# Where the output projection starts, when the residual is loaded, and half a feed-forward tile inside the second norm

## The chip, the core and the metric

The kernel runs on one core of one Trainium2 chip. The metric is the device time of one execution in microseconds (us); lower is better. Engines are named as in the profile: PE is TensorE's matmul, PEld its weight load, DVE is VectorE, ACT is ScalarE, POOL is GpSimd, and SP (SPq) is the queue from which nearly all transfers are issued.

## What is computed

One layer of a hybrid decoder in fp32 for 512 prompt tokens and 8 sequences of 8 new tokens (576 tokens together), model width 2048.

```python
q, kv, gate, z, xbc, dt = split(rmsnorm(x, ln_mix_pre) @ w_in)
A = sparse_attention(q, kv, gate)          # compressed + selected + window branches, 1024 columns
B = grouped_rmsnorm(ssd(xbc, dt) * silu(z))  # state space branch, 1024 columns
x = x + rmsnorm([A | B] @ w_out, ln_mix_post)
h = rmsnorm(x, ln_ffn_pre)
x = x + rmsnorm((gelu(causal_dwconv3(h @ w_gate)) * (h @ w_up)) @ w_down, ln_ffn_post)
```

## The kernel before

Every large product takes three matmuls: both operands are split into a high part and the rest (`w_hi`, `w_lo`, `hT_hi`, `hT_lo`), and hi x hi, lo x hi and hi x lo are summed in PSUM. A weight **unit** is 128 x 512 values. SP loads it into one of four slots (`w_raw`), ACT copies it to `w_hi` (function `hi`), POOL subtracts it into `w_lo` (function `lo`), and PE uses it in 24 matmuls of 288 columns. `hi(u)` waits until PE is through with unit u-2, since `w_hi` and `w_lo` have two slots each; the load of unit u waits for `lo` of unit u-4. Units are counted through the whole kernel: `U_OUT` is the first of the output projection (64 units, four column blocks c of sixteen units k), `U_FFN` the first of the feed-forward part (43 tiles of 128 features, eight units each: four for the gate, four for up), `U_DOWN` the first of the down projection.

Each engine has one program and runs it in order; semaphores tie them together. `join` drains an engine, counts up `phase` and waits for all four engines. The stages that the change touches, in order of time:

- **Compressed branch** (stage 3). For x in 0..9 PE does `hidden(x)` (48 matmuls with the pair transposes of the next x in between) and `second(x-1)`. DVE also normalises the rows of B here (`z_normed`, L1199), in `zs`, by tokens. Its end is `join(3)`.
- **Prompt attention** (stage 5). 32 steps S: DVE takes the row minimum (`scores_min`), ACT the exponential (`probs_exp`), DVE and POOL normalise, PE transposes two steps later (`p_transposes`, L2019) and multiplies with V three steps later (`p_values`, L2040, L2044). ACT copies the transposes out of PSUM (`probs_T_out`, L917). The finished heads go to `mixA` (`prompt_out`, L690), which counts `P_o`. The third probability buffer `scp[2]` shares its place with `w_hi`. Its end is `join(5)`.
- **Mix.** After `join(5)` ACT copies the eight attention columns of the mix into `hT_hi` (L931), DVE subtracts them into `hT_lo` (L1373); PE transposes B (L2067, 40 transposes), and ACT and DVE split the transposes from PSUM (L936, L1378). PE waits for all of it and then begins the projection.
- **Output projection** (L2081). At the end of a column block ACT squares each of the four output tiles (L666) and DVE scales it out of PSUM (L1391, `y_evac`) and adds its square up (L1396), in turn for each tile. At (c, k) = (0, 8) SP issues the four loads of the residual `x2T` (1152 KB each, L556), one behind the other; between units SP also copies a 1 MB window cache from DRAM to DRAM (L550, every eighth unit).
- **First norm.** PE adds up the squares (`square_sums`, L2091), DVE and ACT make the inverse root, PE spreads it over the rows (`rs_rows2`, L2099).
- **Residual and the first gate half.** For the sixteen columns k: DVE multiplies into PSUM (L1405) and adds to `x2T` (L1406); ACT scales the sum twice (L967, L968), POOL subtracts (L1593); PE transposes it (L2119) for ACT to copy out as rows (L954, L955), and multiplies column k of tile 0's gate half.
- **Second norm.** PE transposes the convolution's parameters (few_T 7), computes the up half of tile 0, sums the squares that ACT and DVE made meanwhile (L961, L1411), and spreads the inverse root. DVE copies the parameters (L1419) and then computes tile 0.
- **Feed-forward loop.** PE, ACT and DVE loop over tiles 1..42 (DVE from 0). The gate half lies in PSUM banks 0 and 1, the up half in 2 and 3. DVE scales the gate half out (`g_ready`), convolves, ACT takes the GELU, DVE scales the up half and multiplies.

## Time and profile before

| | |
|---|---|
| three runs | 3276.62, 3278.22 and 3296.93 us, median 3278.22 |
| span of the profiled execution | 3289.3 us |
| PE busy | 3105.5 us, 94% of the span |
| DVE, ACT, POOL busy | 34% each |
| mean granted TensorE clock | 0.963 of full speed |

The profile is one execution, 11.1 us (0.34%) above the median of the runs. A row of the timeline gives the start, the duration, engine, line, operation and tiles; in square brackets stands the idle time of the engine before it and what ended it. The chain of waits is followed back from the last instruction. PEclk is the granted clock: 1.00 is 2.4 GHz, 0.50 is 1.2 GHz.

### The profile page before, as it was taken

What the parts mean: (1) busy time and instruction counts of PE and PEld (TensorE: products, weight loads), DVE (VectorE), ACT (ScalarE), POOL (GpSimd) and SP (SyncE); (2) the same over time, 40 slices, a digit from 0 to 9 for tenths busy, and PEclk for the clock granted to TensorE, in tenths of its full rate; (3) what the DMA queues carried; (4) which work ended last, traced back from release to release, by engine and by line L of the source; (5) the groups of instructions that cost most, each with busy time, mean ns of one, the idle gap of its engine ahead of it and who ended that gap; (6) DMA issues with size and microseconds to landing.
All of it is one profiled execution on the core that took longest, in us unless ns stands there. A gap on an engine that the chain in (4) does not pass through costs nothing.

```text
span 3289.3 us, 56785 instructions
## 1 busy us (share of the span) xinstructions
PE 3105.5 (94%) x21865; PEld 2864.8 (87%) x21865; DVE 1104.5 (34%) x1862; ACT 1118.1 (34%) x2060; POOL 1121.8 (34%) x911
## 2 busy tenths in 40 slices
PE   8999998998797887998899999999999999999998
PEld 7999776767675555998899999999999999999997
DVE  3154100027333565013433232323333234444344
ACT  4222221225233366223533333333333333333333
POOL 2444333224000022334444434434434434343332
PEclk9999999968898899999999999999999999999999
DMA  6333223231544300432322222222222222222233
GB/s 186 83 82 81 76 74 109 56 88 39 102 118 135 55 1 15 158 129 89 101 80 83 83 81 82 83 81 81 83 83 80 83 76 80 80 83 77 77 122 114
DMA packets 385734, 285.25 MB, mean 87 GB/s; under 512 B 95549, under 2 KB 321949, under 8 KB 384270
## 3 DMA queue, kind: packets, MB, share of 16 engines
q1 hardware_dynamic: 382152, 275.50, 29.7%
q10 hardware_dynamic: 3472, 8.26, 0.7%
q8 instruction: 72, 1.18, 0.1%
q14 instruction: 38, 0.31, 0.0%
HBM read 259.98 MB, written 31.97 MB: 89 GB/s over the span
## 4 chain that ended last, share of the span: by engine, by line
PE 71%; issue 14%; POOL 5%; ACT 4%; DVE 4%; SPq 1%; POOLq 0%; DMA 0%; DVEq 0%; ACTq 0%
PE ps L2162 17%; PE ps L1634 11%; PE ps L1636 11%; PE ps L1635 11%; PE ps L2081 5%; POOL w_lo L1508 5%; PE ps L1615 1%; PE ps L2040 1%; ACT scores_p L906 1%; PE ps L1957 1%; PE ps L1694 1%; PE ps L2006 1%; PE ps L1695 1%; PE ps L1696 1%; SPq L524 1%
## 5 line engine op out<-in xcount | busy, mean ns | idle before, releaser
L1580 POOL TENSOR_TENSOR w_lo<-w_raw,w_hi 128x512 fp32r<-128x512 f32 x572 | 738.6, 1292 | 1156.0 <-ACT w_hi L998 656.6
L1634 PE MATMUL ps<-hT_hi,w_hi 128*128 128x288 f32 x3520 | 1047.2, 297 | 3.4 <-DVE ffn_xr L1435 2.8
L1635 PE MATMUL ps<-hT_lo,w_hi 128*128 128x288 f32 x3520 | 1040.2, 296 | 0.0
L1636 PE MATMUL ps<-hT_hi,w_lo 128*128 128x288 f32 x3520 | 1036.7, 295 | 0.0
L1634 PEld LDWEIGHTS ps<-hT_hi,w_hi 128*128 128x128 f32 x3520 | 661.3, 188 | 5.1 <-POOL w_lo L1580 3.0
L1636 PEld LDWEIGHTS ps<-hT_hi,w_lo 128*128 128x128 f32 x3520 | 664.4, 189 | 0.0
L1635 PEld LDWEIGHTS ps<-hT_lo,w_hi 128*128 128x128 f32 x3520 | 662.4, 188 | 0.0
L998 ACT ACTIVATE w_hi<-w_raw 128x512 fp32r<-128x512 f32 x336 | 213.6, 636 | 716.4 <-PE ps L1636 716.4
L1508 POOL TENSOR_TENSOR w_lo<-w_raw,w_hi 128x512 fp32r<-128x512 f32 x176 | 233.3, 1326 | 396.8 <-ACT w_hi L701 396.8
L701 ACT ACTIVATE w_hi<-w_raw 128x512 fp32r<-128x512 f32 x250 | 158.2, 634 | 617.1 <-PE ps L1636 215.3
L684 DVE TENSOR_TENSOR act_lo<-ffn_act_T,act_hi 128x576 fp32r<-128x576 f32 x172 | 220.2, 1281 | 328.6 <-ACT act_hi L677 328.6
L2162 PE MATMUL ps<-act_hi,w_hi 128*128 128x288 f32 x1376 | 296.6, 298 | 15.4 <-DVE ffn_out_T L1460 10.7
L2162 PE MATMUL ps<-act_lo,w_hi 128*128 128x288 f32 x1376 | 296.2, 297 | 0.0
L2162 PE MATMUL ps<-act_hi,w_lo 128*128 128x288 f32 x1376 | 296.2, 297 | 0.0
L2162 PEld LDWEIGHTS ps<-act_hi,w_hi 128*128 128x128 f32 x1376 | 223.8, 191 | 16.2 <-issue 16.2
L675 ACT ACTIVATE w_hi<-w_raw 128x512 fp32r<-128x512 f32 x172 | 109.0, 634 | 356.4 <-PE ps L2162 349.4
L2162 PEld LDWEIGHTS ps<-act_lo,w_hi 128*128 128x128 f32 x1376 | 223.9, 191 | 0.0
L2162 PEld LDWEIGHTS ps<-act_hi,w_lo 128*128 128x128 f32 x1376 | 223.7, 191 | 0.0
L1694 PE MATMUL ps<-w_hi,hT_hi 128*128 128x512 f32 (+1 forms) x400 | 158.3, 396 | 16.5 <-POOL w_lo L1508 9.6
L1695 PE MATMUL ps<-w_hi,hT_lo 128*128 128x512 f32 (+1 forms) x400 | 157.1, 393 | 0.0
L1696 PE MATMUL ps<-w_lo,hT_hi 128*128 128x512 f32 (+1 forms) x400 | 155.9, 390 | 0.0
L1448 DVE TENSOR_TENSOR ffn_act_T<-ps,rs_rows_sb 128x576 f32 x43 | 32.6, 758 | 297.3 <-PE ps L1636 297.3
(370 smaller groups left out, 3885.1 us busy)
## 6 DMA issues: line engine op xcount, KB each, us to landing
w_raw<-in_ffn_w_gate SPq DMA_DIRECT2D x172, 256.0 KB, 2.8
w_raw<-in_ffn_w_up SPq DMA_DIRECT2D x172, 256.0 KB, 2.8
w_raw<-in_ffn_w_down SPq DMA_DIRECT2D x172, 256.0 KB, 2.6
w_raw<-in_w_in SPq DMA_DIRECT2D x144, 256.0 KB, 2.7
w_raw<-in_w_out SPq DMA_DIRECT2D x64, 256.0 KB, 2.8
w_raw<-in_w_in SPq DMA_DIRECT2D x64, 128.0 KB, 2.7
cmp_rows<-in_cache_kv SPq DMA_DIRECT2D x64, 128.0 KB, 3.1
kv_rows<-in_cache_kv SPq DMA_DIRECT2D x32, 256.0 KB
```

Source lines behind the costliest of these rows:

```text
L684: dve.tensor_tensor(a_lo[:, v % 2, :], src, a_hi[:, v % 2, :].bitcast(F32), ALU.subtract).then_inc(alo_done, 1)
L998: act.activation(w_hi[:, j % 2, :], w_raw[:, (U_FFN + j) % 4, :], ACT.Copy).then_inc(hi_done, 1)
L1508: pool.tensor_tensor(w_lo[:, j % 2, :], w_raw[:, j, :], w_hi[:, j % 2, :].bitcast(F32), ALU.subtract).then_inc(lo_done, 1)
L1580: pool.tensor_tensor(w_lo[:, u % 2, :], w_raw[:, u % 4, :], w_hi[:, u % 2, :].bitcast(F32), ALU.subtract).then_inc(lo_done, 1)
L1634: pe.matmul(o, W[0], X[0], start=(k == 0), stop=False)
L1635: pe.matmul(o, W[0], X[1], start=False, stop=False)
L1636: i = pe.matmul(o, W[1], X[0], start=False, stop=(k == KT - 1))
L1694: pe.matmul(o, X[0], W[0], start=(k == 0), stop=False)
L1695: pe.matmul(o, X[1], W[0], start=False, stop=False)
L1696: i = pe.matmul(o, X[0], W[1], start=False, stop=last_)
L2081: m = pe.matmul(ps[:, 2 * f + h, 0:HALF], W[wt], mix[:, k, HALF * h:HALF * h + HALF], start=(k == 0 and x == 0), stop=False, skip_group_ch ...
L2162: m = pe.matmul(ps[:, 2 * f + h, 0:HALF], W[wt], act_[:, v % 2, HALF * h:HALF * h + HALF], start=(k == 0 and x == 0), stop=False, skip_gro ...
```

## The change

1. **Transposing B.** PE transposes `zs` tile by tile in the compressed branch (`z_transposes`, after x = 3, 5, 7, 9 and after `join(3)`), ACT copies each tile back in place (`z_in_place`). DVE counts its `z_normed`.
2. **Start of the projection.** `join(5)` becomes a counting without a wait. In the last probability step (S = 31) ACT makes `hi` of the first two units and `mix_hi` of columns 0 to 3; after the attention it makes the others, three ahead of each `hi` for k = 2 to 5. DVE subtracts column 0 before the last `prompt_out`, the others after it. PE waits for `mix_lo` of column k before unit k, and for the last two heads (`P_o` 16) only before the fourth output tile, whose PSUM banks they hold. `scp[2]` moves away from `w_hi`.
3. **Residual loads.** One of the four at each of (0, 8), (1, 0), (1, 8), (2, 0).
4. **End of a column block.** DVE scales all four tiles out first and adds their squares after that; in the last block the order is tile 0, the sums 0 to 2, tiles 3, 1, 2.
5. **Residual.** The product goes to SBUF (`x2m`), not to PSUM. PE transposes the parameters at k = 3, DVE copies them ahead of k = 6.
6. **Second norm.** Tile 1 is taken out of the loops. PE computes its four gate units in banks 4 and 5: one ahead of the sum of squares, one ahead of the spreading, two after it; then it waits for DVE's `up_done` and computes the up half. ACT makes `hi` of units 8 and 9 of the feed-forward part between the squares.

Semaphores were merged as well (`masks_set` and `hb_ready` into `cmp_set`, `inv2` and `rs2` into `inv_ready` and `rs_ready`), which shifts counts in many waits; these lines are left out below.

```diff
@@ SP, output projection
-                    if c == 0 and k == 8:
+                    if (c, k) == (0, 8):
                         sp.wait_ge(phase, 24)
                         sp.wait_ge(xT_stored, 64)
-                        for j in range(4):
-                            sp.dma_start(x2T[:, 4 * j:4 * j + 4, :], dram(xTd, ...)).then_inc(ld_x, 16)
                         sp.wait_ge(out_stored, 208)
+                    if (c, k) in ((0, 8), (1, 0), (1, 8), (2, 0)):
+                        j = 2 * c + k // 8 - 1
+                        sp.dma_start(x2T[:, 4 * j:4 * j + 4, :], dram(xTd, ...)).then_inc(ld_x, 16)
@@ new functions, ACT and DVE
+        def z_in_place(act, t):
+            act.wait_ge(xT_ready, KT + t + 1)
+            if t < 4:
+                act.activation(zs[:, t, :], ps[:, 6:8, :].rearrange("p b c -> p (b c)"), ACT.Copy).then_inc(zT_evac, 1)
+            else:
+                act.activation(zs[:, 4, 0:512], ps[:, 2, :], ACT.Copy).then_inc(zT_evac, 1)
+        def mix_hi(act, k):
+            if k < 8:
+                act.activation(hT_hi[:, k, :], mixA[:, k, :], ACT.Copy).then_inc(ms_hi, 1)
+            else:
+                act.activation(hT_hi[:, k, 0:NP].rearrange("p (t c) -> p t c", t=4), zT4[:, :, k - 8, :], ACT.Copy)
+                act.activation(hT_hi[:, k, NP:TOK], zT5[:, k - 8, :], ACT.Copy).then_inc(ms_hi, 1)
+        def mix_lo(dve, k):
+            dve.wait_ge(ms_hi, k + 1)
...
@@ ACT, end of the attention
-            join(act, 5)
-            for k in range(8):
-                act.activation(hT_hi[:, k, :], mixA[:, k, :], ACT.Copy).then_inc(ms_hi, 1)
...
+                if S == NSTEP - 1:
+                    hi(U_OUT)
+                    hi(U_OUT + 1)
+                    act.wait_ge(P_o, 8)
+                    for k in range(4):
+                        mix_hi(act, k)
+            act.sem_inc(phase, 1)
+            act.wait_ge(P_o, 16)
+            act.wait_ge(zT_evac, 5)
             for c in range(4):
                 for k in range(KT):
-                    hi(U_OUT + KT * c + k)
+                    if c == 0 and 2 <= k < 6:
+                        for m in range(3 * k - 2, 3 * k + 1):
+                            mix_hi(act, m)
+                    if c or k >= 2:
+                        hi(U_OUT + KT * c + k)
@@ ACT, second norm
-            for k in range(8, KT):
+            for k in range(8, 12):
                 x2_square(k)
+            hi(U_FFN + 8)
+            for k in range(12, KT):
+                x2_square(k)
+            hi(U_FFN + 9)
...
-            with act.Fori(1, FT) as f:
+            for j in range(2, 5):
+                hi(U_FFN + 8 + j)
+            gelu(1)
+            for j in range(5, 8):
+                hi(U_FFN + 8 + j)
+            with act.Fori(2, FT) as f:
@@ DVE, attention and projection
+                    if S == NSTEP + 3:
+                        dve.wait_ge(P_pv, NSTEP)
+                        mix_lo(dve, 0)
                     prompt_out(dve, (S - 7) // 4)
-            join(dve, 5)
...
             for c in range(4):
-                for f in range(4):
+                for f in ((0, 3, 1, 2) if c == 3 else range(4)):
+                    if f == 3 and c == 3:
+                        for h in range(3):
+                            mix_square_add(c, h)
                     m = 4 * c + f
                     dve.wait_ge(sq_ready, m + 1)
                     dve.tensor_scalar(halves(mo[:, m, :]), ps[:, 2 * f:2 * f + 2, 0:HALF], ...).then_inc(y_evac, 1)
-                    ... (copy or add of msq[:, f, :] into msa)
+                if c < 3:
+                    for f in range(4):
+                        mix_square_add(c, f)
@@ DVE, residual
+                if k == 6:
+                    ffn_params()
-                ch(dve.tensor_tensor(ps[:, 4:6, 0:HALF], halves(mo[:, k, :]), halves(flat(6)), ALU.mult))
-                dve.tensor_tensor(halves(x2T[:, k, :]), halves(x2T[:, k, :]), ps[:, 4:6, 0:HALF], ALU.add).then_inc(x2_ready, 1)
+                ch(dve.tensor_tensor(x2m[:], mo[:, k, :], flat(6), ALU.mult))
+                dve.tensor_tensor(x2T[:, k, :], x2T[:, k, :], x2m[:], ALU.add).then_inc(x2_ready, 1)
@@ PE, compressed branch
+            def z_transposes(t):
+                t0, n = TILES[t]
+                pe.wait_ge(z_done, 20 + 4 * (t + 1))
+                ...
+                for k in range(8):
+                    o = ps[:, 6 + k // 4, 128 * (k % 4):128 * (k % 4) + n] if t < 4 else ps[:, 2, n * k:n * k + n]
+                    i = pe.transpose(o, zs[0:n, t, 128 * k:128 * k + 128], ident[0:n, 0:n])
+                i.then_inc(xT_ready, 1)
             for x in range(CX):
                 hidden(x)
                 if x:
                     second(x - 1)
+                if x >= 3 and x % 2:
+                    z_transposes(x // 2 - 1)
             second(CX - 1)
             join(pe, 3)
+            z_transposes(4)
@@ PE, projection
-            join(pe, 5)
-            for e in range(2 * NTT):
-                ... (40 transposes of zs)
-            pe.wait_ge(hT_lo_done, KT + 2 * NTT)
-            pe.wait_ge(ms_lo, 8)
+            pe.sem_inc(phase, 1)
             for c in range(4):
                 for k in range(KT):
                     pe.wait_ge(lo_done, u + 1)
+                    if c == 0:
+                        pe.wait_ge(ms_lo, k + 1)
                     for f in range(4):
+                        if k == 0 and c == 0 and f == 3:
+                            pe.wait_ge(P_o, 16)
@@ PE, residual and second norm
+                if k == 3:
+                    ffn_params_T()
...
-            (11 transposes of the parameters)
             pe.wait_ge(x2s_ready, KT)
             feat_tile(2, U_FFN + 4)
+            gate_unit(0)
             pe.wait_ge(sq_added, 31)
             square_sums(0, [xsa[:]])
+            gate_unit(1)
             rs_rows2(3)
-            with pe.Fori(1, FT) as f:
+            gate_unit(2)
+            gate_unit(3)
+            pe.wait_ge(up_done, 1)
+            feat_tile(2, U_FFN + 12)
+            with pe.Fori(2, FT) as f:
```

## Rows read from the trace of the kernel before

**Rows 1.** Page, part 4: the chain that ended last, by engine.
```profile
PE 71%; issue 14%; POOL 5%; ACT 4%; DVE 4%; SPq 1%; POOLq 0%; DMA 0%; DVEq 0%; ACTq 0%
```

**Rows 2.** Timeline, end of the attention to the first matmul of the projection.
```profile
1300.62 1.41 DVE L690 COPY mix_attn<-ps 64x512 f32<-64x512 f32 x2 [8.67 <-PE ps L2044]
...
1302.13 3.71 PE L2067 MATMUL ps<-con,zs 128*128 128x128 f32 x32 [1.56 <-DVEq L191]
...
1313.96 0.85 PE L2081 MATMUL ps<-hT_hi,w_hi 128*128 128x288 f32 x2 [3.79 <-DVE hT_lo L1378]
```

**Rows 3.** Timeline of ACT around the start of the projection and the residual loads.
```profile
1302.11 4.71 ACT L931 ACTIVATE hT_hi<-mix_attn 128x576 fp32r<-128x576 f32 x8 [5.21 <-DVEq L191]
...
1318.85 0.64 ACT L701 ACTIVATE w_hi<-w_raw 128x512 fp32r<-128x512 f32 x1 [6.56 <-PE ps L2081]
...
1346.23 1.29 ACT L701 ACTIVATE w_hi<-w_raw 128x512 fp32r<-128x512 f32 x2 [7.55 <-DMA w_raw<-in_w_out]
1353.09 0.63 ACT L701 ACTIVATE w_hi<-w_raw 128x512 fp32r<-128x512 f32 x1 [5.57 <-PE ps L2081]
```

**Rows 4.** Stretches of 2 us: PE, PEld, DVE, ACT, POOL busy, PEclk, DMA, GB/s.
```profile
1348.00:1350.00 2.00, 1.74 (x7) 1.74 (x8) 0.00 (x0) 0.00 (x0) 1.44 (x2) 0.50 0.29 94
```

**Rows 5.** Timeline of PE in the attention's last transposes.
```profile
1290.54 0.92 PE L2019 MATMUL ps<-con,scores_p 128*128 128x128 f32 x6 [1.24 <-ACT pT_prompt L917]
```

**Rows 6.** Chain of waits, first two changes of the column block.
```profile
1376.15 46.67 PE ps L2081 x348
...
1429.16 5.86 PE ps L2081 x42
```

**Rows 7.** Timeline of DVE and POOL at the second of these changes.
```profile
1426.49 1.28 POOL L1580 TENSOR_TENSOR w_lo<-w_raw,w_hi 128x512 fp32r<-128x512 f32 x1 [2.38 <-ACT w_hi L701]
...
1427.05 1.33 DVE L1396 TENSOR_TENSOR mix_square_sums<-mix_square_sums,mix_squares 128x576 f32<-128x576 f32 x1
```

**Rows 8.** Timeline of PE in the first norm.
```profile
1534.45 0.38 PE L2091 MATMUL ps<-con,mix_square_sums 128*128 128x1 f32 x2 [1.50 <-DVE mix_square_sums L1396]
...
1537.60 2.07 PE L1615 MATMUL ps<-con 128*128 128x512 f32 x2
```

**Rows 9.** Timeline of four engines in the residual loop, and the parameter copies behind it.
```profile
1553.86 0.74 PE L2119 MATMUL ps<-con,x_T 128*128 128x128 f32 x5
...
1555.14 1.42 POOL L1593 TENSOR_TENSOR hT_lo<-x_scaled,hT_hi 128x576 fp32r<-128x576 f32 x1 [0.80 <-ACT hT_hi L968]
...
1555.50 0.75 DVE L1406 TENSOR_TENSOR x_T<-x_T,ps 128x576 f32<-128x576 f32 x1
...
1556.11 0.78 ACT L967 ACTIVATE x_scaled<-x_T,small 128x576 f32<-128x576 f32 x1
...
1558.08 0.79 ACT L967 ACTIVATE x_scaled<-x_T,small 128x576 f32<-128x576 f32 x1
...
1597.32 1.69 DVE L1419 COPY ffn_params_T<-ps 128x120 f32<-128x120 f32 x11
```

**Rows 10.** Timeline of ACT and PE from the up half of tile 0 into the loop.
```profile
1579.73 0.63 ACT L701 ACTIVATE w_hi<-w_raw 128x512 fp32r<-128x512 f32 x1 [1.02 <-PE ps L1636]
...
1584.02 0.64 ACT L701 ACTIVATE w_hi<-w_raw 128x512 fp32r<-128x512 f32 x1 [1.35 <-PE ps L1636]
...
1597.46 2.17 PE L2091 MATMUL ps<-con,x_square_sums 128*128 128x1 f32 x10 [3.94 <-DVE x_square_sums L1411]
1600.40 2.69 PE L2099 MATMUL ps<-con,small 128*128 128x128 f32 x10 [0.77 <-ACT small L984]
1605.91 0.60 PE L1634 MATMUL ps<-hT_hi,w_hi 128*128 128x288 f32 x1 [2.82 <-DVE ffn_xr L1435]
...
1611.46 0.63 ACT L998 ACTIVATE w_hi<-w_raw 128x512 fp32r<-128x512 f32 x1 [1.64 <-PE ps L1636]
...
1637.06 0.64 ACT L998 ACTIVATE w_hi<-w_raw 128x512 fp32r<-128x512 f32 x1 [0.47 <-PE ps L1636]
```

**Rows 11.** Waits of PE in the compressed branch, 838 to 965 us: total, times, longest.
```profile
PE ps L1851 <- DVE pairs_T_lo L1205: 3.3, 5, 0.8
```

More of the change, by code:

```diff
@@ L328, in build @@
         KTp = at("K_T_prompt", [128, 2, 2, 512], XF)
-        scp = [at(f"scores_p{i}", [128, 4, 512], RA + 49152 + 8192 * i if i < 2 else RW + 8192) for i in range(3)]
+        scp = [at(f"scores_p{i}", [128, 4, 512], RA + 49152 + 8192 * i if i < 2 else XF + 11520) for i in range(3)]
         ld_TT, kp_mm, kp_evac = sem("ld_TT"), sem("kp_mm"), sem("kp_evac")
@@ L1391, in _, with ffn_params @@
                     dve.tensor_scalar(halves(mo[:, m, :]), ps[:, 2 * f:2 * f + 2, 0:HALF], gains[:, 16 + m:17 + m], None, ALU.mult).then_inc(y_evac, 1)
-                    if m == 0:
-                        dve.tensor_copy(msa[:], msq[:, f, :]).then_inc(sq_added, 1)
-                    elif m < 15:
-                        dve.wait_ge(sq_added, m)
-                        dve.tensor_tensor(msa[:], msa[:], msq[:, f, :], ALU.add).then_inc(sq_added, 1)
+                if c < 3:
+                    for f in range(4):
+                        mix_square_add(c, f)
+            def ffn_params():
+                dve.wait_ge(few_T, 7)
+                for bank, blocks, j0, j1 in ((4, 4, 0, 6), (5, 4, 6, FB - 1), (5, 3, FB - 1, FB)):
+                    jj = j0 % 6
+                    src = ps[:, bank, 80 * jj:80 * (jj + j1 - j0)].rearrange("p (j b r) -> p b j r", b=4, r=20)
+                    for b in range(blocks):
+                        dve.tensor_copy(fwT[:, FB * b + j0:FB * b + j1, :], src[:, b])
             dve.wait_ge(sum3_ready, 1)
@@ L1426, in _, with ffn_tile @@
             dve.sem_inc(phase, 1)
-            with dve.Fori(0, FT) as f:
+            def ffn_tile(f, b):
                 P = lambda m: fwT[:, bass.ds(f, 1), m:m + 1].rearrange("p a c -> p (a c)")
@@ L1452, in _ @@
                 dve.wait_ge(f_ch, f * 4 + 4)
+            ffn_tile(0, 0)
+            ffn_tile(1, 4)
+            with dve.Fori(2, FT) as f:
+                ffn_tile(f, 0)
             join(dve, 7)
@@ L1572, in _ @@
                                        ALU.mult, ALU.mult).then_inc(P_q, 1)
-            join(pool, 5)
+            pool.sem_inc(phase, 1)
             def lo_loop(u0, turns):
@@ L2120, in x2_transposes, with ffn_params_T @@
                 i.then_inc(xT_ready, 1)
+            def ffn_params_T():
+                pe.wait_ge(ld_cw, 48 + 12 * 16)
+                for j in range(FB):
+                    m = 80 if j < FT - 3 * FB else 60
+                    i = pe.transpose(ps[:, 4 + j // 6, 80 * (j % 6):80 * (j % 6) + m], fwst[0:m, 128 * j:128 * j + 128], ident[0:m, 0:m])
+                i.then_inc(few_T, 1)
             x2_transposes(0)
```

130 lines of the change are left out of this document (65 added, 65 removed).

## The prediction

> **What bounds the kernel now.** I read the page first: the chain that ended last is PE's for 71%, and most of its "issue" is PE too [rows 1]. So a change pays where PE stands still, or runs at half clock after standing still. I then listed PE's waits, followed the timeline engine by engine through each stretch that the diff touches, and took the granted clock there from the stretches of 2 us. In the dense parts one unit takes 3.20 us: one turn of the feed-forward loop, eight units, is 1637.06 - 1611.46 = 25.60 us [rows 10]. Nothing in the change makes a unit cheaper. What it can win are five places, all between 1300 and 1634 us.
>
> **1. Attention to projection.** The attention ends at 1300.6, where DVE's last `prompt_out` begins. PE then does 32 transposes for 3.71 us, waits, and starts the projection at 1313.96 [rows 2]. The first unit runs at half clock: ACT's third `hi`, which waits for its end, comes at 1318.85 [rows 3], so it took some 4.7 us and not 3.20. Afterwards, with the transposes gone, PE waits only for the subtraction of column 0, 0.7 us (a DVE add of this size needs 0.6 us behind its obstacle [rows 7]), and unit 0 ends at 1300.6 + 0.7 + 3.2 = 1304.5. `P_o` 16 comes 1.41 us after that subtraction [rows 2], which is before the fourth tile of unit 0 needs it (2.4 us in). Against 1318.7 that saves 14.1 us.
>
> Part of it is given back. The two `hi` and four `mix_hi` stand on ACT ahead of the last two steps' copies out of PSUM. They cost 2 x 0.64 + 4 x 4.71/8 = 3.6 us [rows 3], and PE waits for exactly these copies already: 1.24 us [rows 5]. So the attention's tail slips by 3.6 us. PE's pause there becomes 4.9 us. A pause of 3.8 us ahead of 1313.96 [rows 2] was followed by that slow unit 0, and the one behind the residual loads by matmuls at 0.50, which is 1.2 GHz [rows 4]. What such a spell cost: 1.5 us in unit 0, 2.2 us in the first loop unit (1605.91 to 1611.4 [rows 10]), and 0.5 us after the residual loads (below). I take 1.2. Net gain **9.3 us**; bounds 14.1 - 3.6 - 2.2 = 8.3 and 10.5. ACT's further `mix_hi` (three in 1.8 to 2.4 us, plus 0.64) stay inside a unit, and DVE's too.
>
> **2. Residual loads.** ACT waited 7.55 us for a weight behind the four loads instead of the usual 3.20 - 0.64 = 2.56, and the next two units took 6.86 instead of 6.40: 5.0 + 0.46 = 5.45 us [rows 3]. A weight is asked for four units ahead of its use, 12.8 us; four loads in front of it overran that by 5.0. One load is a quarter of that transfer, so it hides. The last three pass 8, 16 and 24 weight loads on SP; DVE wants them only after the first norm, 32 units or 100 us behind the last. Gain **5.4 us**; at worst it comes back at each load (a rival).
>
> **3. Ends of column blocks.** Tile 3 of the next block starts at 1376.15 and 1429.16, 53.01 us apart [rows 6], and 16 units are 51.2: 1.81 us lost, three times. The last scaling stands behind a square add, which takes 1.33 us since POOL's `w_lo` runs from 1426.49 to 1427.77 [rows 7]. With all scalings first (a DVE pass of this size out of PSUM takes 0.75 [rows 9]) tile 3 is free before PE has done tiles 0 to 2 (2.4 us). Gain **5.4 us**; bounds 4.4 and 5.4.
>
> **4. First norm.** PE's filler matmuls end 1.50 us ahead of the sums of squares, and those can then start at once. They run mostly at full clock, some 2.3 us and not 3.15 (1534.45 to 1537.60; ten of them cold take 2.17) [rows 8, 10]. Gain **2.3 us**; bounds 1.5 (no warmer than before) and 4.4 (the clock holds through the spreading, whose cold length is about double).
>
> **5. Residual loop: a loss.** `ffn_params` waits for PE's eleven parameter transposes. They cost 1584.02 - 1579.73 - 3.20 = 1.1 us [rows 10] and now stand behind the transposes of k = 4, at 1553.86 [rows 9], so they end near 1555.5. The copies, 1.69 us [rows 9], and then product and sum of k = 6 (0.79 us each) follow: 1558.8. ACT wants k = 6 at 1556.11 [rows 9]. ACT bounds this loop and doesn't catch up: -2.7 us. Besides, the sum of the residual now has two inputs in SBUF. The DVE add of that kind was held until POOL's instruction ended, 1.33 us for 0.6 of work [rows 7]; with one input in PSUM it takes 0.75 while POOL works beside it. In this loop POOL works 1.42 us of the 1558.08 - 1556.11 = 2.0 that ACT needs for a column [rows 9], so DVE's pair, 0.75 + 1.33 and its waits, comes to some 2.2 against ACT's 2.0: 10 columns x 0.2 = 2.0. Together **-4.6 us**; bounds -2.7 (the add stays hidden) and -2.7 - 10 x 0.58 = -8.5 (it shows whole).
>
> The Trainium skill, page "SBUF — State Buffer", section "Who interferes with whom", says that a DVE instruction with two SBUF inputs contends with a GpSimd one that reads SBUF, and that the loser blocks for a whole instruction. The row of the square add, 1.33 us, agrees, but it alone doesn't say whether the residual's add is of that kind; the rule does. By the rule this part is -4.6; without it -2.7, and the total 1.9 us better.
>
> **6. Second norm.** Count from 1579.7, the end of tile 0's gate half [rows 10]. Before: parameters, up half, a pause of 3.94 us for DVE's adds, the sums 2.17, the spreading 2.69, 2.82 us of waiting for DVE, a slow first unit to 1611.4, seven more: 1633.8, or 54.1 us. After: up half 12.8; gate unit 0 to 16.0 (its `hi` stands behind twelve squares on ACT and its `lo` is done near 11.6); adds done near 17.2 (before 17.7; 1.1 earlier without the parameters, 0.6 later by two more `lo` of POOL); sums at full clock 1.1, to 18.3; unit 1 to 21.5; spreading 1.35, to 22.9; units 2 and 3 to 29.3. Meanwhile DVE copies the spread rows, scales tile 0 out (2.8 us, 1603.1 to 1605.9), convolves (estimate 3.1, four steps) and scales the up half (0.8): 29.6. Then the up half of tile 1, to 42.4. Gain **11.7 us**; bounds 9.5 (DVE or ACT 2 us later) and 12.4.
>
> **7. Transposes of B, earlier.** 32 transposes take 3.71 us [rows 2]; with the short tile 4.8 us move into the compressed branch. PE waits there five times for DVE, 3.3 us together [rows 11], at just the places where the transposes go. What is left: 3 x 0.3 (0.93 for eight, less a wait of 0.66), 0.5 at the last x, 0.6 after `join(3)`, where the small transposes come later. ACT's copies back (four of 1024 columns, by L931 about 1.1 us each) fall into PE's next `hidden`, some 9 us during which ACT only copies pairs. **-2.0 us**; bounds 0 and -4.8.
>
> Peeling a tile, the merged semaphores and the counting in place of `join(5)` add no work that PE waits for; they are covered by its 25.60 us turns.
>
> **Sum.** 9.3 + 5.4 + 5.4 + 2.3 - 4.6 + 11.7 - 2.0 = 27.5 us. Against the profiled span, 3289.3, that makes 3261.8. That execution lies 11.1 us above the median, so I take the difference over to the median: 3278.2 - 27.5 = **3250.7**, or 0.84% less; with the parts' errors not all on one side, 3245.5 to 3257.
>
> **Rivals.**
> - *All of it is hidden.* The clock holds in the tail and in the first norm, the adds and the transposes stay covered: 10.5 + 5.4 + 5.4 + 4.4 - 2.7 + 12.4 - 0.6 = 34.8, **3243.4**. For it: PE does some work in both pauses. Against: the three pauses near 4 us that I priced were all followed by slow matmuls.
> - *Each residual load stalls by itself.* If one load holds the queue as long as four did, part 2 becomes -3 x 5.4 instead of +5.4: 27.5 - 21.8 = 5.7, **3272.5**. For it: weights, the 1 MB window copies and the loads share one queue. Against: the window copies, which stand between the units elsewhere too, leave no wait of PE in the list of its waits.
> - *The residual loop gets bound by DVE and POOL* (-8.5), and the two handoffs of part 6 slip (9.5): 27.5 - 3.9 - 2.2 = 21.4, **3256.8**.
> - *Slower than before: the loop's turn.* Taking tile 1 out shifts where DVE, ACT and POOL stand against PE when the loop begins. Were some hand-over late by x in every turn, 41 turns cost 41x; from x = 0.67 us on the gain is gone, and at 1.0 us the kernel takes 3250.7 + 41 = **3291.7**. Against: the turn is PE's own 192 matmuls, and ACT's `hi` waits for PE with 0.47 us to spare at its tightest place [rows 10].
>
> **How the numbers follow.** My forecast, with all that lies between 3245.5 and 3257 (the third rival at its end), has 0.74; all hidden 0.13; each load stalls 0.08; a slower turn 0.05. The predicted time is the forecast's, 3251. The range 3243 to 3262 holds the forecast, most of the first rival and half-way cases of the second, about 0.85. About 1% (32.8 us) is what a measurement of this kernel can tell from no change. Faster by more needs the first rival: 0.13. Slower by more: 0.04, the last rival nearly whole. The rest is within 1%: 0.83.
>
> **What the profile will show.** Right: no PE transposes of `zs` after the attention; PE's first L2081-like matmul within 1.5 us of its last product with V; ACT's copies in the tail 3.6 us later; no 7.55 us wait of ACT for a weight; changes of block 51.2 us apart; a pause of ACT of 2 to 3 us at k = 6 of the residual; the up half of tile 1 ending 42 us after tile 0's gate half; turns of 25.60. I am wrong if weights come late after a residual load, if ACT's or DVE's wait for one another takes the place of PE's pause in the second norm, or if the compressed branch grows by more than 5 us.

## The result and the profile after

| | kernel before | changed kernel |
|---|---|---|
| median, ten runs each | 3286.0 us (3271.84 to 3296.93) | 3262.3 us (3252.72 to 3280.06) |
| ratio | | 0.9937, 95% interval 0.9917 to 0.9957 |
| span of the profiled execution | 3289.3 us | 3260.4 us |

The change makes the kernel 0.63% faster, by 20.7 us of 3286 (14 to 27), which is within 1%. The time lies 0.3 us above the upper end of my range, 3262, and 11 us above the predicted 3251. The three runs that I was shown of the kernel before, median 3278.22, lay low: ten runs have 3286.0, and later sets of 13, 17 and 11 runs 3287.6, 3290.6 and 3290.4.

Spans of the two profiles differ by 28.9 us, more than the medians do, so I cut both at the same instructions. Each row of this table ends where the next begins; the instants are starts or ends of rows of the timeline. "Again" are further profiles of the same two kernels (first experiment).

| stretch, us | before | again | after | again | third |
|---|---|---|---|---|---|
| start to first transposes of the cache rows | 844.6 | 846.8 | 846.6 | 846.5 | 841.4 |
| compressed branch, to the attention's first scores | 269.4 | 269.4 | 269.4 | 270.0 | 269.4 |
| attention, to ACT's last exponential | 176.1 | 175.9 | 175.8 | 176.8 | 175.9 |
| to the end of the projection's first unit | 28.7 | 28.9 | 20.4 | 20.9 | 20.4 |
| rest of the projection | 212.4 | 209.1 | 201.5 | 201.5 | 201.5 |
| to the first transposes of the residual | 12.4 | 12.4 | 7.8 | 9.1 | 7.8 |
| to the end of the gate half of tile 0 | 36.1 | 36.1 | 40.8 | 40.8 | 41.6 |
| to the end of the up half of tile 1 | 54.1 | 54.1 | 47.2 | 47.2 | 47.1 |
| to the down projection (41 turns) | 1054.2 | 1054.2 | 1054.2 | 1054.2 | 1054.2 |
| down projection | 565.5 | 566.5 | 560.8 | 567.5 | 567.1 |
| to the end | 35.8 | 34.7 | 35.8 | 35.8 | 35.8 |

The stretches of the change repeat from profile to profile within about a microsecond, except two that are discussed below. Their means differ by 8.2 + 9.2 + 4.2 - 5.0 + 6.9 = 23.5 us, less 0.2 in the compressed branch: **23.3 us**. In the first pair alone they make 26.0; the other 2.9 us between the two spans lie in stretches that the change does not touch, the down projection above all.

The page, part 4, of the changed kernel (the chain that ended last, by engine; compare [rows 1]): the chain is PE's as before.

```profile
PE 73%; issue 13%; POOL 5%; ACT 3%; DVE 3%; SPq 2%; POOLq 0%; DVEq 0%; DMA 0%; ACTq 0%
```

The timeline of ACT and then PE from the attention's last copies into the projection, changed kernel (compare [rows 2, 5]):

```profile
1291.80 1.13 ACT L731 ACTIVATE w_hi<-w_raw 128x512 fp32r<-128x512 f32 x2
1292.84 2.39 ACT L683 ACTIVATE hT_hi<-mix_attn 128x576 fp32r<-128x576 f32 x4
1295.13 0.83 ACT L950 ACTIVATE pT_prompt<-ps 128x384 f32<-128x384 f32 x2
...
1295.65 1.54 PE L2099 MATMUL ps<-con,scores_p 128*128 128x128 f32 x6 [4.57 <-ACT pT_prompt L950]
...
1307.43 0.43 PE L2124 MATMUL ps<-pcT_prompt,v_cmp 31*64 31x128 f32 x4
1308.82 0.51 PE L2155 MATMUL ps<-hT_hi,w_hi 128*128 128x288 f32 x2 [0.95 <-DVE hT_lo L692]
```

PE waits 4.57 us for ACT's copies behind the six new ones, where it waited 1.24 before [rows 5]. But the projection starts 0.95 us behind the attention, not 13.4. The clock in between, from the stretches of 2 us (columns as in [rows 4]), is 0.50, which is 1.2 GHz:

```profile
1296.00:1298.00 2.00, 2.00 (x12) 1.28 (x12) 0.00 (x0) 1.18 (x3) 0.82 (x1) 0.50 1.39 450
...
1300.00:1302.00 2.00, 2.00 (x12) 1.57 (x8) 0.00 (x0) 0.60 (x1) 0.00 (x0) 0.51 0.31 116
```

In the projection that wait is the only one left in the list of PE's waits (total, times, longest); the one behind the residual loads [rows 3, 4] and those at the block ends [rows 6, 7] are gone:

```profile
PE ps L2155 <- DVE hT_lo L692: 1.0, 1, 1.0
```

The timeline of the first norm (PE; compare [rows 8]), the residual (ACT and DVE; [rows 9]) and the second norm (ACT, DVE, PE; [rows 10]):

```profile
1517.43 0.26 PE L2165 MATMUL ps<-con,mix_squares 128*64 128x1 f32 x2
1517.61 1.13 PE L1679 MATMUL ps<-con 128*128 128x512 f32 x2
1518.58 1.42 PE L2173 MATMUL ps<-con,small 128*128 128x128 f32 x10
...
1532.63 0.77 ACT L1005 ACTIVATE hT_hi<-x_T,small 128x576 fp32r<-128x576 f32 x1
...
1537.13 0.78 ACT L1004 ACTIVATE x_scaled<-x_T,small 128x576 f32<-128x576 f32 x1 [1.57 <-DVE x_T L1471]
...
1533.95 1.70 DVE L1458 COPY ffn_params_T<-ps 128x120 f32<-128x120 f32 x11 [3.00 <-PE ps L2201]
...
1562.39 0.63 ACT L731 ACTIVATE w_hi<-w_raw 128x512 fp32r<-128x512 f32 x1 [1.02 <-PE ps L1700]
...
1564.81 16.43 DVE L1476 TENSOR_TENSOR x_square_sums<-x_square_sums,x_squares 128x576 f32<-128x576 f32 x15
...
1581.30 1.67 PE L2165 MATMUL ps<-con,x_square_sums 128*128 128x1 f32 x10 [2.35 <-DVE x_square_sums L1476]
...
1588.77 1.41 PE L2173 MATMUL ps<-con,small 128*128 128x128 f32 x10
...
1609.60 0.64 ACT L1044 ACTIVATE w_hi<-w_raw 128x512 fp32r<-128x512 f32 x1 [2.56 <-PE ps L1700]
```

The first norm runs warm. ACT stands at column 6 for DVE, which copies parameters. In the second norm PE waits 2.35 us for DVE's sixteenth square; then the sums take 1.67 us, and the gate unit between them and the spreading takes until 1588.77, about 5.8 us. The stretches of 2 us there say why:

```profile
1582.00:1584.00 2.00, 2.00 (x10) 1.97 (x10) 0.41 (x3) 0.52 (x2) 0.00 (x0) 0.50 0.03 9
1584.00:1586.00 2.00, 2.00 (x10) 2.00 (x10) 0.00 (x0) 0.26 (x1) 1.27 (x1) 0.50 0.00 0
1586.00:1588.00 2.00, 2.00 (x10) 2.00 (x10) 0.00 (x0) 0.00 (x0) 0.00 (x0) 0.50 0.46 130
```

PE is busy all the time, with ten products in 2 us instead of seventeen. The up half of tile 1 ends 1609.60 - 1562.39 = 47.2 us after the gate half of tile 0; I had said 42.4.

### The profile page after: what moved, and what is told of

It is laid out like the page before. It is cut to its first block, busy times and chain, and to the rows that moved or that the text cites. A ratio compares the mean times of both kernels' runs of the same rounds, so it can differ in the third digit from the quotient of the medians.

```text
span 3260.4 us, 56706 instructions
## 1 busy us (share of the span) xinstructions
PE 3097.8 (95%) x21865; PEld 2859.7 (88%) x21865; DVE 1093.2 (34%) x1868; ACT 1011.3 (31%) x1988; POOL 1128.3 (35%) x911
## 4 chain that ended last, share of the span: by engine, by line
PE 73%; issue 13%; POOL 5%; ACT 3%; DVE 3%; SPq 2%; POOLq 0%; DVEq 0%; DMA 0%; ACTq 0%
PE ps L2255 17%; PE ps L1698 11%; PE ps L1700 11%; PE ps L1699 11%; PE ps L2155 6%; POOL w_lo L1572 5%; SPq L527 1%; PE ps L1679 1%; PE ps L2120 1%; ACT scores_p L939 1%; PE ps L2037 1%; PE ps L1758 1%; PE ps L1759 1%; PE ps L2086 1%; PE ps L1760 1%
## 5 line engine op out<-in xcount | busy, mean ns | idle before, releaser
L2255 PE MATMUL ps<-act_hi,w_hi 128*128 128x288 f32 x1376 | 295.0, 296 | 15.4 <-DVE ffn_out_T L1524 10.7
L1492 DVE TENSOR_TENSOR ffn_xr<-ps,rs_rows_sb 128x288 f32<-128x288 f32 x43 | 19.6, 457 | 393.2 <-PE ps L1700 393.2
```

What stands on the lines that cost most here:

```text
L2255: m = pe.matmul(ps[:, 2 * f + h, 0:HALF], W[wt], act_[:, v % 2, HALF * h:HALF * h + HALF], start=(k == 0 and x == 0), stop=False, skip_gro ...
```

## Experiments

**Both kernels again.** No edit.

> The changed kernel again, unedited, timed beside the kernel before. Theory A (my steps were nearly right, and only the base was off: 3278.2 was the median of three runs of a kernel whose ten runs have the median 3286.0): the stretches between the same instructions repeat the first profile of the changed kernel within 1 us each, about 26 us better than before in the stretches that the change touches, and the ratio comes out near 1 - 26/3286 = 0.992. Theory B (the gain is really smaller, about 20 us, and the first profile flatters it): the ratio stays near 0.9937 and some stretch that the change does not touch is longer than before in both profiles, by 5 us or more.

> The kernel before again, for a second profile. Theory A (whole runs differ by where the clock happens to fall after the same short pauses, as at the block changes of the down projection, and not in the stretches of the change): the stretches that the change touches repeat the first profile within 1 us, and the difference of the spans lies in stretches with a granted clock below 1.00 that the change leaves alone. Theory B: the stretches of the change themselves differ by several us from one profile to the other, so that 26 us is partly chance.

> The changed kernel once more, on the same chip as its repaired version. If the stretches tell the whole story, its ratio to the kernel before is 0.993 +- 0.002 (23 us of 3287), and the repaired version lies 14 us below it.

The changed kernel had ratios of 0.9936 (0.9908 to 0.9965) and 0.9937 (0.9913 to 0.9962), with medians of 3267.0 and 3265.9 us against 3287.6 and 3290.6. The profiles are the columns "again" and "third". The two profiles of the kernel before agree within 0.2 us in each stretch of the change but the rest of the projection, 212.4 and 209.1. The stretches of the change give 23.3 us, 0.71%, inside each of the three intervals; the ratios themselves say 20.7. So the 26 us of theory A were 3 too many, since the first profile of before has the dearer stall (next paragraph). Theory B's extra length in an untouched stretch is not there in a fixed place: the down projection took 560.8 us in one profile of the changed kernel and 567.5 in the next, and the work ahead of the compressed branch 836.9 to 846.8 over all profiles. In these profiles the larger differences in work that nobody changed lie there. For whole runs the mean granted clock goes with the time: in the set of 13 runs of the kernel before it is 0.959 and 0.960 in the two longest (3307.8 and 3302.2 us) and 0.970 or 0.971 in the three shortest (3269.1 to 3271.5).

The timeline of ACT in the second profile of the kernel before, at the residual loads, against 7.55 us in [rows 3]:

```profile
1346.30 1.27 ACT L701 ACTIVATE w_hi<-w_raw 128x512 fp32r<-128x512 f32 x2 [5.52 <-DMA w_raw<-in_w_out]
```

The same four loads cost 5.4 us in one execution and 209.1 - 201.5 - 5.4 = 2.2 in the other.

**Parts 3 and 4 undone.**

```diff
-                    if (c, k) in ((0, 8), (1, 0), (1, 8), (2, 0)):
-                        j = 2 * c + k // 8 - 1
+                    for j in range(4 if (c, k) == (0, 8) else 0):
@@ DVE, block ends
-                for f in ((0, 3, 1, 2) if c == 3 else range(4)):
+                for f in range(4):
...
-                if c < 3:
-                    for f in range(4):
-                        mix_square_add(c, f)
+                    if m < 15:
+                        mix_square_add(c, f)
```

> The changed kernel with parts 3 and 4 of the change undone: the four residual loads one behind the other at (0, 8), and in every column block the scaling and the adding of squares in turn, tile by tile. From the end of the first unit to the end of the projection: 212.4 and 209.1 us before, 201.5 in both profiles of the changed kernel. Theory A (three stalls of 1.81 us at the block ends and one behind the loads, whose size differs from run to run, 2 to 5.5 us): 201.5 + 5.4 + 2 to 5.5 = 209 to 212.5, the stall behind the loads at one place between units 8 and 14. Rival (part of the gain came from the earlier start, which shifted the loads against the window copies): 207 or less. The first norm, from the last product of the projection to the first transposes of the residual, goes from 7.8 to 9.1 back to 12.4.

The rest of the projection took 209.8 us. The timeline of ACT and the list of PE's waits of this kernel:

```profile
1331.01 1.28 ACT L730 ACTIVATE w_hi<-w_raw 128x512 fp32r<-128x512 f32 x2 [6.21 <-DMA w_raw<-in_w_out]
```

```profile
PE ps L2150 <- DVE mix_out_T L1443: 3.7, 5, 1.2
PE ps L2150 <- POOL w_lo L1639: 2.6, 1, 2.6
```

One stall behind the loads, 209.8 - 201.5 - 5.4 = 2.9 us, and those at the block ends: theory A. Cut unit by unit, only four of these 63 differ from 3.20 us: the tenth of the first block by 2.8 and the first one of each later block by 1.8. In the two profiles of the kernel before it is the same four, with 5.4 and 2.1 in the first place. The first norm took 11.0 us, not 12.4.

**Tail: ACT's six copies spread over earlier steps.**

```diff
-                if S == NSTEP - 1:
-                    hi(U_OUT)
-                    hi(U_OUT + 1)
-                    act.wait_ge(P_o, 8)
-                    for k in range(4):
-                        mix_hi(act, k)
+                if S == 24:
+                    act.wait_ge(P_o, 8)
+                if 24 <= S < 28:
+                    mix_hi(act, S - 24)
+                if 28 <= S < 30:
+                    hi(U_OUT + S - 28)
```

> The changed kernel with ACT's four column copies and two weight copies taken from behind the last probability step and put one at a time behind the steps S = 24 to 29, where ACT then waits 1.7 to 2.7 us for PE's transposes anyway. Theory A (the tail's slip is these six copies standing in front of the copies that PE waits for, 3.5 us, and PE's half clock after its 4.6 us pause, 2 us): from ACT's last exponential to the end of the first projection unit 20.5 us becomes 15 us, PE's longest pause there falls to about 1.2 us and the clock stays at 1.00. Rival (the slip is ACT's and DVE's contention or the order of the last steps, and the copies only show it): the stretch stays at 19 us or more, or the steps S = 24 to 29 grow by the 3.5 us.

The timeline of ACT and PE in this kernel:

```profile
1242.90 0.67 ACT L683 ACTIVATE hT_hi<-mix_attn 128x576 fp32r<-128x576 f32 x1
...
1275.23 0.61 ACT L731 ACTIVATE w_hi<-w_raw 128x512 fp32r<-128x512 f32 x1
...
1287.57 0.92 PE L2099 MATMUL ps<-con,scores_p 128*128 128x128 f32 x6 [1.23 <-ACT pT_prompt L950]
...
1298.55 0.50 PE L2155 MATMUL ps<-hT_hi,w_hi 128*128 128x288 f32 x2 [0.95 <-DVE hT_lo L692]
```

From the last exponential (1287.14) to the end of the first unit (1302.08) 14.9 us instead of 20.4; PE's pause is back at 1.23, the clock at 1.00, and the steps before took 176.5 us against 175.8 to 176.8. Theory A. The slip was 5.5 us: some 3.5 of copies (PE's pause shrank by 3.3) and 2.0 of half clock. About 0.7 us of it goes back in the attention. The steps S = 24 to 29 took 38.5 us here and 34.1 in the first profile of the changed kernel, but 10.2 us of the 38.5 ran at half clock and none of the 34.1; the earlier steps had that much less of it, and over all 32 steps, from the first exponential to the last, both profiles have 13.7 us at half clock and take 175.6 and 174.9 us.

**Second norm: filler products in PE's pause.**

```diff
             gate_unit(0)
+            keep_busy(7, 5)
             pe.wait_ge(sq_added, 31)
```

> The changed kernel with five filler products of 512 columns on PE (0.47 us each) between the first gate unit of tile 1 and the sums of squares, where PE stood still for 2.35 us. Theory A (the second gate unit took 6.4 us because the clock fell after that pause): the sums take 1.1 us and not 1.67, the unit 3.2 us, and the up half of tile 1 ends about 43.5 us after the gate half of tile 0 instead of 47.2. Rival (the unit was slow because its high or low weights came late from ACT or POOL): it still takes over 5 us, with waits between its products, and the end stays at 47.

The timeline of PE and one stretch of 2 us:

```profile
1573.43 4.46 PE L1679 MATMUL ps<-con 128*128 128x512 f32 x10
1577.72 1.16 PE L2165 MATMUL ps<-con,x_square_sums 128*128 128x1 f32 x10
1582.11 1.42 PE L2173 MATMUL ps<-con,small 128*128 128x128 f32 x10
```

```profile
1580.00:1582.00 2.00, 2.00 (x17) 2.00 (x17) 0.00 (x0) 0.17 (x1) 1.29 (x1) 1.00 0.00 0
```

The clock held, the sums took 1.16 us, and the gate unit 1582.11 - 1578.88 = 3.2 us: theory A, the unit was slow for the clock and not for its weights. The up half ended at 45.9 us and not at 43.5, since a filler takes 0.89 us (ten records in 4.46 us; I had read 0.47 from records that are halves), so the last ones delayed the sums by 1.9 us. The price of the pause is not one number. Eight profiles of kernels with this order and no filler have 47.1 to 47.3 us. A ninth, of the kernel with late parameter copies (next experiment), has the same pause, 2.36 us, but sums of 1.26 us at full clock and a gate unit of 4.7, and its up half ended at 45.8.

**Residual: the two causes apart.** One kernel makes only the parameter copies late:

```diff
-                if k == 6:
-                    ffn_params()
...
                 dve.tensor_tensor(x2T[:, k, :], x2T[:, k, :], x2m[:], ALU.add).then_inc(x2_ready, 1)
+            ffn_params()
```

> The changed kernel with DVE's eleven parameter copies taken from ahead of column 6 to behind column 15 of the residual, where DVE waits 10 us for ACT's squares; the sum of the residual keeps its two inputs in SBUF. From the first transposes of the residual to the end of the gate half of tile 0: 36.1 us before, 40.8 after. My step 5 (the copies cost 2.7, the held add 2.0): 38.1 to 38.3. Rival 1 (the copies are all of it, the rest is PE's 1.1 us of parameter transposes): 37.2 or less. Rival 2 (ACT's pause only moves, since POOL's pace bounds the loop): over 40.

The other has them late and the product in PSUM:

```diff
-                if k == 6:
-                    ffn_params()
-                ch(dve.tensor_tensor(x2m[:], mo[:, k, :], flat(6), ALU.mult))
-                dve.tensor_tensor(x2T[:, k, :], x2T[:, k, :], x2m[:], ALU.add).then_inc(x2_ready, 1)
+                ch(dve.tensor_tensor(ps[:, 4:6, 0:HALF], halves(mo[:, k, :]), halves(flat(6)), ALU.mult))
+                dve.tensor_tensor(halves(x2T[:, k, :]), halves(x2T[:, k, :]), ps[:, 4:6, 0:HALF], ALU.add).then_inc(x2_ready, 1)
+            ffn_params()
@@ PE
-                if k == 3:
+                if k == 14:
                     ffn_params_T()
```

> The changed kernel with the product of the residual in PSUM as before, the parameter transposes behind the transposes of column 15 and the parameter copies behind column 15 on DVE. The same stretch, 40.8 us after. My step 5 (the add with two SBUF inputs is held by POOL and costs 2.0 of the 4.6): 36.1 + 1.1 = 37.2, and 1 us or more below the kernel that only makes the copies late. Rival (the held add stays hidden, only the copies cost): the same as that kernel within 0.5 us.

To the end of the gate half: 39.1 us with late copies, 36.8 with the product in PSUM as well. So the copies cost 1.7, and the second step is worth 2.3. That step moves two things, the product and PE's parameter transposes, from behind column 4 to the end of the loop, so 2.3 is not the sum's alone: up to ACT's last scaling of a column the two kernels differ by 3.35 us (34.30 and 30.95 us after the first transposes), and the end of the stretch, where only the second has the transposes, takes 1.0 back. To the kernel before, where the transposes stand after this stretch, 36.8 - 36.1 = 0.7 is left. The groups of POOL in the residual (count | busy us, mean ns), first with the product in SBUF (14 of the 16 columns), then in PSUM, and between them a line from the list of ACT's waits of the former; then DVE's sum in the changed kernel and with the product in PSUM:

```profile
L1656 POOL TENSOR_TENSOR hT_lo<-x_scaled,hT_hi 128x576 fp32r<-128x576 f32 x14 | 22.5, 1612 | 13.3 <-ACT hT_hi L1005 13.3
```

```profile
ACT x_scaled L1004 <- POOL hT_lo L1656: 1.4, 2, 0.8
```

```profile
L1656 POOL TENSOR_TENSOR hT_lo<-x_scaled,hT_hi 128x576 fp32r<-128x576 f32 x16 | 22.6, 1415 | 13.6 <-ACT hT_hi L1005 13.6
```

```profile
L1471 DVE TENSOR_TENSOR x_T<-x_T,mix_scaled 128x576 f32<-128x576 f32 x16 | 15.9, 996 | 0.6
```

```profile
L1469 DVE TENSOR_TENSOR x_T<-x_T,ps 128x576 f32<-128x576 f32 x16 | 12.1, 754 | 0.6
```

POOL's subtraction takes 1612 ns beside DVE's sum and 1415 without the clash. Behind the first column ACT then waits for POOL (1.4 us) and for PE (1.3 us), not for DVE, and in the kernel with the product in PSUM it never waits for POOL in this loop.

**Transposes of B: twice, and most of them left out.**

```diff
-                for k in range(8):
+                for k in [*range(8), *range(8)]:
@@ the other kernel
+                for k in range(1 if 0 < t < 4 else 8):
```

> The changed kernel with every transpose of B made twice into the same place in PSUM (PE does 4.6 us more, nothing else changes). From the first transposes of the compressed branch to the first scores of the prompt attention: 269.4 us in the kernel before, 269.4 and 270.0 in the changed one. Theory A (PE waits 10 us there for loads of the cache rows, and the 40 transposes only fill that wait): the stretch grows by less than 1.5 us. My step 7 (2.0 us of the transposes show, the waits they fall into are the 3.3 us for DVE): with the waits used up, nearly all of the second set shows, 4 us or more.

> The changed kernel with one instead of eight transposes of B for the tiles 1 to 3, so most of B's columns in the mix are left over from earlier work in PSUM; the waits and copies around them stay. PE has 21 transposes less, 2.4 us. From the first to the last transposes of the cache rows in the compressed branch: 95.1 to 95.5 us in the changed kernel, 96.8 with all transposes twice. Theory A (the first set fills PE's wait of 11 us for the cache rows): 95.3 again, with the wait longer by some 2 us. My step 7 (part of the first set shows): 94.3 or less.

The first kernel's stretch up to the attention took 273.3 us, 3.3 to 3.9 more than the changed kernel's: between the two theories. But that stretch took 265.8 to 270.0 us in the kernels with one set, so it decides nothing. The shorter one, from the first to the last transposes of the cache rows, took 96.6 us before, 95.1 to 95.5 in the changed kernel, 96.8 with all transposes twice, 94.9 with 21 fewer, and 94.7 to 96.0 over all kernels with one set. PE's waits there, changed kernel and then with 21 fewer (for the kernel before, [rows 11] and 12.3 us for the cache rows):

```profile
PE ps L1898 <- DMA cmp_rows<-in_cache_kv: 10.9, 3, 5.8
PE ps L1915 <- DVE pairs_T_lo L1252: 1.3, 2, 0.8
```

```profile
PE ps L1898 <- DMA cmp_rows<-in_cache_kv: 9.4, 2, 5.2
PE ps L1915 <- DVE pairs_T_lo L1252: 2.1, 4, 0.8
```

The first set is hidden as far as these profiles can tell: leaving out 2.4 us of work gains 0.4, less than the kernels scatter by. With it both waits got shorter, for DVE from 3.3 to 1.3 us and for the cache rows from 12.3 to 10.9. That the cache rows' wait is the one that takes it (theory A) is not shown: with 21 fewer that wait did not get longer, the one for DVE did. With all transposes twice the cache rows' wait is 1.3 us, but it is 1.6 in the kernel with the fillers, whose compressed branch is the changed kernel's; both have 30.7 us at half clock there, against 17.1 in the first profile of the changed kernel.

**Three repairs together.** The spread tail, the product in PSUM, and the second norm in another order:

```diff
@@ PE
             gate_unit(0)
+            gate_unit(1)
             pe.wait_ge(sq_added, 31)
             square_sums(0, [xsa[:]])
-            gate_unit(1)
             rs_rows2(3)
@@ ACT (hi of units 9 and 10 earlier)
-            for k in range(12, KT):
+            for k in range(12, 14):
                 x2_square(k)
             hi(U_FFN + 9)
+            for k in range(14, KT):
+                x2_square(k)
+            hi(U_FFN + 10)
             act.wait_ge(inv_ready, 4)
...
-            for j in range(2, 5):
+            for j in range(3, 5):
```

> Three repairs of the changed kernel in one: the column and weight copies of ACT behind the steps S = 24 to 29 (as in the run that spread them), the product of the residual in PSUM with the parameter copies behind the loop (as in the run with it there), and in the second norm two gate units of tile 1 ahead of the sums of squares, the spreading right behind them, two units after it; ACT's weight copies for these come two squares and one norm earlier. Theory (PE's pause of 2.35 us and the half clock after it cost the second norm 4.9 us): from the last exponential to the end of the first unit 15.0 us, the residual 36.8, the up half of tile 1 42 to 43 us after the gate half of tile 0 instead of 47.2, clock 1.00 there but for the spreading. Together 5.5 + 4.0 + 4.5 = 14 us under the changed kernel, a ratio to the kernel before near 0.989. Rival (the second norm is bound by the chain squares, sums, root, spreading, scaling, and not by PE): the up half still ends 46 us or more after the gate half, with PE waiting for DVE ahead of it.

3257.8 us (3255.3 to 3262.2), ratio 0.9917 (0.9885 to 0.995), 8.2 us below the changed kernel's 3265.9 of the same set; the stretches say 5.5 + 4.0 + 2.9 = 12.4. The two intervals overlap, so the runs leave open how much the repairs gain, and in the profile 3.5 us come back in the attention, 179.4 us with 20.5 at half clock. The second norm took 44.3 us, more than I expected. The timeline of PE and the stretch behind the sums:

```profile
1575.35 1.26 PE L2167 MATMUL ps<-con,x_square_sums 128*128 128x1 f32 x10
1577.38 2.27 PE L2175 MATMUL ps<-con,small 128*128 128x128 f32 x10 [0.77 <-ACT small L1028]
```

```profile
1578.00:1580.00 2.00, 2.00 (x9) 1.66 (x9) 0.32 (x1) 0.00 (x0) 1.23 (x1) 0.50 0.00 0
```

So the same version with one filler there:

```diff
             square_sums(0, [xsa[:]])
+            keep_busy(7, 1)
             rs_rows2(3)
```

> The repaired version with one filler product of 512 columns on PE (0.89 us) between the sums of squares and the spreading. In the repaired version PE stood still there for only 0.77 us, behind ten sums of one column each, and the clock was 0.50 afterwards for 3.3 us; the spreading took 2.27 us and the next unit 4.3. Theory (the fall comes from the pause with the one-column products ahead of it, and costs 1.9 us): the spreading takes 1.42 us, both following units 3.2, and the up half of tile 1 ends 42.5 us after the gate half of tile 0 instead of 44.3; ratio to the kernel before near 0.990. Rival (the pause is too short to matter and the clock falls for what PE did longer ago): the clock still falls, and the up half ends at 44 or later, since the filler only delays.

```profile
1570.99 1.26 PE L2167 MATMUL ps<-con,x_square_sums 128*128 128x1 f32 x10
...
1573.14 1.42 PE L2175 MATMUL ps<-con,small 128*128 128x128 f32 x10
```

```profile
1574.00:1576.00 2.00, 2.00 (x15) 1.81 (x14) 1.24 (x4) 0.00 (x0) 0.88 (x1) 1.00 0.01 1
```

The clock held and the second norm took 42.8 us, as the theory said. But this is one profile of each, and the clock does not always do the same behind the same instructions. In this very profile it fell in the tail, behind the pause of 1.24 us at which it had held in the other two kernels with spread copies, and the tail took 16.4 us and not 14.9 (PE, and a stretch of 2 us):

```profile
1289.01 0.92 PE L2101 MATMUL ps<-con,scores_p 128*128 128x128 f32 x6 [1.24 <-ACT pT_prompt L950]
```

```profile
1292.00:1294.00 2.00, 2.00 (x15) 1.34 (x12) 0.00 (x0) 0.00 (x0) 1.51 (x2) 0.52 0.27 79
```

In the first norm of the changed kernel's second profile it fell with no pause at all, behind twenty products of one column and a filler; the same instructions ran at 1.00 in the first:

```profile
1519.50 1.31 PE L1679 MATMUL ps<-con 128*128 128x512 f32 x2
1520.61 2.53 PE L2173 MATMUL ps<-con,small 128*128 128x128 f32 x10
```

So that the filler is what kept the clock is likely, not shown. This kernel has 3254.3 us (3245.4 to 3258.7) and the ratio 0.9899 (0.9868 to 0.993): 1.0% below the kernel before.

## Why the prediction was wrong

**The step that failed first: the base.** "That execution lies 11.1 us above the median, so I take the difference over to the median." The span was the ordinary value and the median of three the outlier: 3289.3 us against medians of 3286.0 to 3290.6 in larger sets. Of the 11.6 us by which I was low, 3286.0 - 3278.2 = 7.8 are this step, and the other 3.8 are the sum's. My sum against the span, 3261.8, comes near the measured 3262.3, 3267.0 and 3265.9, but partly by luck: a span is some 2 us below the time of its run (3260.4 and 3262.4 us for the changed kernel), so this execution lay a few us above the median of ten, and the sum was about as much too large. Before I trust a median of three I should ask what moves it: here runs of one kernel scatter by 25 us, its error was over a third of the effect, and the range needed room for it.

**The sum: 27.5 expected, 23.3 found.** By parts:

| part | expected | measured |
|---|---|---|
| 1 attention to projection | +9.3 | +8.2 |
| 2, 3 residual loads, block ends | +10.8 | +9.2 (10.9 and 7.6) |
| 4 first norm | +2.3 | +4.2 (3.3 to 4.6) |
| 5 residual loop | -4.6 | -5.0 |
| 6 second norm | +11.7 | +6.9 |
| 7 transposes of B | -2.0 | -0.2 |

*Part 6* is the mis-sized term: 4.8 us. I let the squares be added 17.2 us after the gate half and the clock hold. The sum started at 18.9. The 1.1 us that I took off for the moved parameters never counted, since DVE's sixteen squares set the time, not PE: they start 1.24 us behind the gate half in both kernels, and with two more weight subtractions of POOL beside them they end 1.2 us later than before, where I had allowed 0.6. So PE paused for 2.35 us, and the clock that I had priced at two other places fell here too: 0.5 in the sums, 2.6 in the gate unit (the fillers' kernel shows both gone; in the kernel with late copies the same pause cost 1.6 us of clock, not 3.1). I had treated a pause with work on either side as harmless.

*Part 1* went as told, to the order of events. The copies cost the 3.6 us that I gave them (3.5), the half clock 2.0 and not 1.2. Both bounds of the part stood on that clock, and the upper row, 2.2, was the nearer one.

*Part 2* is right in cause; its size is not one number. One profile gave 5.4 us, the other 2.2, and putting the loads back 2.9. I had taken the one that I saw.

*Part 3* came out whole: with both stalls gone, 63 units took 201.5 us, 3.20 each. *Part 4* ran nearly to its upper bound, as the clock held through the spreading in two of three profiles; in the one with 9.1 us it fell.

*Part 5* has nearly the right sum, and the copies cost 1.7 where I had 2.7. The rest, some 3 us, is the sum with two SBUF inputs, for which I had 2.0, together with PE's parameter transposes, which I had counted only for when they end; the runs don't part these two. And for the sums I made DVE the late one. DVE is done with the residual ten us early; it is POOL's subtraction that gets longer and holds ACT. The rule of the Trainium skill, page "SBUF — State Buffer", section "Who interferes with whom", is borne out: with one input in PSUM POOL takes 1415 ns, with two in SBUF 1612 to 1652. It also says that the one who issues second blocks, and that I didn't use: here both sides pay, DVE's sum 996 ns on the mean instead of 754.

*Part 7* showed next to nothing. With it the waits for DVE shrank by 2.0 us, somewhat less than the 2.8 that I had let them take, and those for the cache rows by 1.4; these I had in the list of waits (12.3 us before) and passed over for the smaller ones that stood at the right lines.

**The rivals.** "All hidden" fell in the tail and the second norm, where the clock went down. No load stalls by itself, and the loop's turn stayed 25.60 us. Nearest came the third, 21.4 us: the residual loop cost 5.0 and the second norm gave 6.9, each for another reason than the rival's. That the time stays within 1% had 0.83 of my chances.

**What stays open.** Why the compressed branch up to its last transposes got 1.3 us shorter with more work in it, and why the down projection, the same in all these kernels, takes 560.8 us in one execution and 568.7 in another (the last kernel's) with the same three pauses of PE, 10.7 us together. Nor does any run here show why the clock falls behind one short pause and holds behind the next.

## What to carry to other kernels

Take the base of an estimate from as many runs as there are, the profiled one too, and write its error into the range when the effect is under 1%. For every pause of PE that a change leaves or makes, allow for the half clock behind it, as a range: here 3.1 us in most profiles and 1.6 in one behind a pause of 2.4 us, 1.6 or nothing behind 1.2. Fill the pause with products that end before the awaited value is there; too many fillers cost their own time. A copy that must be made early belongs where its engine already waits for another, not ahead of what the other waits for.

## What I had not expected of the hardware

- The granted clock fell to 0.50 behind a pause of PE of only 0.77 us with ten products of one column ahead of it, and once behind twenty such products and a filler with no pause. With 0.89 us of 512-column products in place of the 0.77 us pause it stayed at 1.00, in one profile.
- The loop of the kernel before loads ACT's function tables twice a turn (1.28 us each); the changed kernel, which makes tile 1's GELU ahead of the loop, not at all (that this is the reason is not shown). It saves no time, since a turn is PE's. Timeline of ACT in the kernel before, then in the changed one:

```profile
2010.88 1.28 ACT L998 ACT_TABLE_LOAD   x1
...
2017.28 1.28 ACT L990 ACT_TABLE_LOAD   x1
```

```profile
2019.20 0.64 ACT L1044 ACTIVATE w_hi<-w_raw 128x512 fp32r<-128x512 f32 x1 [2.56 <-PE ps L1700]
2019.74 0.62 ACT L1031 ACTIVATE gelu_gate<-ffn_xc 128x512 f32<-128x512 f32 x1
```
